# Key ranking started in the query projection at 12 tiles a unit, and four buffers for the second expert table

### What does this kernel compute?

```python
q = (xt @ w_pq).reshape(t, PK_HEADS, 2, PK_DQ // 2)
scores = jnp.einsum('thpc,hpnc->thpn', q, sub_keys)
s1, i1 = lax.top_k(scores[:, :, 0], 16)
s2, i2 = lax.top_k(scores[:, :, 1], 16)
cand_s = (s1[..., :, None] + s2[..., None, :])      # 256 candidates a head
top_s, sel = lax.top_k(cand_s, 16)                  # idx from i1, i2
gates = jax.nn.softmax(top_s, axis=-1)
pre = jnp.einsum('tkd,td->tk', expert_u[idx], x)
act = jax.nn.gelu(pre, approximate=False) * gates
out = jnp.einsum('tk,tkd->td', act, expert_v[idx])
```

### Which lines change?

- A unit of ranking takes 12 tiles instead of 8. The first two units move to the second half of the query projection (8 of its tiles a unit, called at 12 points), so the first `weigh` comes at the first tiles of the first table and the last at its tile 200 instead of 160. The scratch of the ranking moves elsewhere.
- The stage of the second table has four buffers, and ACT and DVE fill them two tiles ahead of their use. The `gated` multiply moves ahead of the tile.
- Rows fetched from the second table go into four buffers of half rows instead of two. Two of them lie over activations of the second table's experts, so its second half is run in another order of blocks (4 to 7, 0 to 3, 8 to 31).
- The fetched rows are consumed at other tiles: those of the first table at tiles 2 to 140 (before 2 to 127), those of the second at 147 to 253 (before 136 to 250). The loads that prepare the fetches are issued by ACT 8 rounds (of 4 tiles) later.

```diff
-UNIT_TILES = 8
+UNIT_TILES = 12
+LAST_WEIGH = WEIGH_TILES * (WEIGHINGS - 1) + GATE_TILES
+SECOND_ORDER = ((0, 4, 4), (4, 8, -4), (8, G_BLOCKS, 0))
+AHEAD = 2
+FEW_SLOTS = 4
...
-            FEW_ROUND = WEIGHINGS * WEIGH_ROUNDS + 4
+            FEW_ROUND = LAST_WEIGH // 4 + 2
...
-                        hold(act, "act", lo_used, T_V + v - 1)
-                    act.activation(stage[:, c % 2:c % 2 + 1, 0:MANY], experts[:, ds(4 * i + c, 1), :],
-                                   ACT.Copy).then_inc(stage_hi_ready, 1)
...
+            def stage_chunk(v, r, c, first=False):
+                if not first:
+                    hold(act, "act", lo_used, T_V + v - 3)
+                act.activation(stages[c][:, 0:MANY].unsqueeze(1), experts[:, ds(4 * r + c, 1), :],
+                               ACT.Copy).then_inc(stage_hi_ready, 1)
...
+            def query_tile(u, k):
+                n = PQ_CHUNKS + UNIT_TILES * 2 // 3 * u + 2 * (k // 3) + k % 3
+                if k % 3 < 2:
+                    rest_tile(dve, *tile_at(T_PQ, 0, 4, n)[:3])
+                    if n % 2 == 1:
+                        take_query(n // 2 - 1, (n // 2 - 1) % 2)
+
+            dve.wait_ge(scores_ready, TB)
+            for u in range(WEIGH_UNITS):
+                choose(u, lambda k: query_tile(u, k))
+            rest_tile(dve, *tile_at(T_U, 0, 4, 0)[:3])
+            take_query(PQ_CHUNKS - 1, 1)
+            weigh(0)
+            dve.wait_ge(scores_ready, 8)
+            for w in range(1, WEIGHINGS):
+                with dve.Fori(0, WEIGH_UNITS) as u:
+                    choose(WEIGH_UNITS * w + u, lambda k: expert_tile(w, u, k))
                 weigh(w)
...
-            FEW_U_FROM, FEW_U_TO, FEW_V_FROM, FEW_V_TO = 2, 127, 136, 250
+            FEW_U_FROM, FEW_U_TO, FEW_V_FROM, FEW_V_TO = 2, 140, 147, 253
...
             def value_tile(half, i, c):
                 v = CHUNKS * half + 4 * i + c
-                dve.wait_ge(stage_hi_ready, v + 1)
-                dve.tensor_tensor(stage[:, c % 2:c % 2 + 1, MANY:2 * MANY], experts[:, ds(4 * i + c, 1), :],
-                                  stage[:, c % 2:c % 2 + 1, 0:MANY].bitcast(F32), ALU.subtract).then_inc(stage_lo_ready, 1)
                 rest_tile(dve, T_V + v, c % RAW, c % SPLIT)
+                if v + AHEAD < 2 * CHUNKS:
+                    stage_rest(v + AHEAD)
...
-                    if n >= 1:
+                    slot, _ = few_slot(n, q)
+                    m = 2 * (n - FEW_STEPS) + q
+                    if m >= FEW_SLOTS:
+                        pool.wait_ge(few_done, 2 * n + q - FEW_SLOTS + 1)
+                    elif m >= 2:
+                        pool.wait_ge(stage_lo_ready, CHUNKS + 14)
+                    elif n >= 1:
                         pool.wait_ge(few_done, 2 * n + q - 1)
-                    pool.indirect_dma_start(few_rows[:, q * TILE:(q + 1) * TILE], None,
...
+                    pool.indirect_dma_start(few_slots[slot], None, ...
```

More of the change, by code:

```diff
@@ L171, in build @@
         ids = small[:, 0:2 * P].bitcast(U32).rearrange("p (q u r) -> p q u r", q=2, u=PK_HEADS)
-        few_sum = small
+        stages = [stage[:, 0, 0:2 * MANY], stage[:, 1, 0:2 * MANY], act_pair[:, 0, 0:2 * MANY], act_pair[:, 1, 0:2 * MANY]]
         def region(start, *shape):
@@ L205, in build, with few_slot @@
         ones_ready = sem("ones_ready")
+        def few_slot(n, q):
+            if n < FEW_STEPS:
+                return q, n + 1
+            m = 2 * (n - FEW_STEPS) + q
+            return m % FEW_SLOTS, m // FEW_SLOTS + 1 + (FEW_STEPS if m % FEW_SLOTS < 2 else 0)
         def hold(eng, name, s, value):
@@ L443, in build @@
         scores_quad = region(28672, 4, 2, TB, 2 * P)
[L444 to L450, removed]
+        key_in, key_work = region(26624, 2, P), region(26880, 2, P)
+        cand, cand_work = region(27136, TOPK, TOPK), region(27392, TOPK * TOPK)
+        picked = region(27648, 2, TOPK, TOPK)
+        key_top, key_index = region(28160, 2, TOPK), region(28192, 2, TOPK).bitcast(U32)
+        key_index_f = region(28224, 2, TOPK)
+        best, best_index = region(28256, TOPK), region(28272, TOPK).bitcast(U32)
+        best_index_f, ranks_f = region(28288, TOPK), region(28320, 2, TOPK)
         best_all = region(22528, 16, TOPK)
@@ L480, in build @@
                                                         sem("few_read"))
-        few_rows_in, x_few_ready, few_landed = sem("few_rows_in"), sem("x_few_ready"), [sem(f"few_landed{b}") for b in range(2)]
+        few_rows_in, x_few_ready, few_landed = sem("few_rows_in"), sem("x_few_ready"), [sem(f"few_landed{b}") for b in range(FEW_SLOTS)]
         few_done, few_pre, few_gelu = sem("few_done"), sem("few_pre"), sem("few_gelu")
@@ L574, in _, with value_block @@
             v_tiles = v_table.rearrange("(p c) (h f) -> h c p f", c=CHUNKS, h=2)
-            def value_block(j, half=0):
+            def value_block(j, half=0, moved=0):
                 for k in range(RAW):
                     n, slot, _, _ = tile_at(T_V + CHUNKS * half, j, RAW, k)
-                    load_tile(sp, n, slot, v_tiles[half][ds(j * RAW + k, 1)].rearrange("a p f -> (a p) f"))
+                    load_tile(sp, n, slot, v_tiles[half][ds((j + moved) * RAW + k, 1)].rearrange("a p f -> (a p) f"))
             for tb in range(TB):
@@ L592, in _ @@
                 value_block(G_BLOCKS - 2 + buf)
-            with sp.Fori(0, G_BLOCKS) as m:
-                value_block(m, half=1)
+            for start, stop, moved in SECOND_ORDER:
+                with sp.Fori(start, stop) as m:
+                    value_block(m, half=1, moved=moved)
             stream(T_PLE, w_ple, 0, 1)
@@ L818, in _ @@
                 act.activation(gates3[:, units], gates3[:, units], ACT.Exp).then_inc(gates_exp, 1)
-                expert_round(WEIGH_ROUNDS * (w + 1) - 1)
-            FEW_ROUND = WEIGHINGS * WEIGH_ROUNDS + 4
-            with act.Fori(WEIGHINGS * WEIGH_ROUNDS, FEW_ROUND) as i:
+                if w > 0:
+                    expert_round(WEIGH_ROUNDS * w)
+                if w < WEIGHINGS - 1:
+                    with act.Fori(WEIGH_ROUNDS * w + 1, WEIGH_ROUNDS * (w + 1)) as i:
+                        expert_round(i)
+            FEW_ROUND = LAST_WEIGH // 4 + 2
+            with act.Fori(LAST_WEIGH // 4, FEW_ROUND) as i:
                 expert_round(i)
@@ L843, in _, with value_round @@
                 expert_round(i)
-            def value_round(half, i, first=False):
-                if half == 0:
-                    hold(act, "act", gated, i + 1)
+            def stage_chunk(v, r, c, first=False):
[3 more added lines that the diff above has]
+                               ACT.Copy).then_inc(stage_hi_ready, 1)
+            def value_round(half, i, here, following, first=False):
                 for c in range(4):
                     v = CHUNKS * half + 4 * i + c
-                    if not (first and c < 2):
-                        hold(act, "act", lo_used, T_V + v - 1)
-                    act.activation(stage[:, c % 2:c % 2 + 1, 0:MANY], experts[:, ds(4 * i + c, 1), :],
-                                   ACT.Copy).then_inc(stage_hi_ready, 1)
                     round_tile(act, T_V + v, c % RAW, c % SPLIT, T_V // RAW + CHUNKS // RAW * half + i)
@@ L857, in value_round @@
                         gelu_chunk(CHUNKS - 2 + c, c)
[L859 to L864, removed]
+                    if c < 4 - AHEAD:
+                        stage_chunk(v + AHEAD, here, c + AHEAD)
+                    elif following is not None:
+                        if half == 0 and c == 4 - AHEAD and i is not G_BLOCKS - 1:
+                            hold(act, "act", gated, i + 2)
+                        stage_chunk(v + AHEAD, following, c + AHEAD - 4)
+            act.wait_ge(gated, 1)
+            for c in range(AHEAD):
+                stage_chunk(c, 0, c, first=True)
+            value_round(0, 0, 0, 1, first=True)
+            with act.Fori(1, G_BLOCKS - 1) as i:
+                value_round(0, i, i, i + 1)
+            value_round(0, G_BLOCKS - 1, G_BLOCKS - 1, SECOND_ORDER[0][2])
+            with act.Fori(0, 3) as i:
+                value_round(1, i, i + 4, i + 5)
+            value_round(1, 3, 7, 0)
             act.wait_ge(few_pre, 1)
             act.activation(few_act[:], few_act[:], ACT.Gelu).then_inc(few_gelu, 1)
-            with act.Fori(FEW_GELU_ROUND, CHUNKS // 8) as i:
-                value_round(1, i)
+            with act.Fori(4, 7) as i:
+                value_round(1, i, i - 4, i - 3)
+            value_round(1, 7, 3, 8)
+            with act.Fori(8, CHUNKS // 8) as i:
+                value_round(1, i, i, i + 1)
             act.wait_ge(stage_lo_ready, CHUNKS + CHUNKS // 2)
@@ L871, in _ @@
             act.dma_start(p_rows, p_t).then_inc(p_landed, 16)
-            with act.Fori(CHUNKS // 8, CHUNKS // 4 - 1) as i:
-                value_round(1, i)
+            with act.Fori(CHUNKS // 8, G_BLOCKS - 1) as i:
+                value_round(1, i, i, i + 1)
```

(74 more changed lines are left out.)

21 lines of the change are left out of this document (10 added, 11 removed).

### Where does the old version spend its time?

How to read it: one execution, slowest core, us unless ns; L and a number is a source line. 1 busy time by engine, 2 the same in 40 slices (tenths; PEclk the granted TensorE clock), 3 DMA queues, 4 the chain that set the end, 5 groups by cost and what they waited for, 6 DMA issues and landing times.

```text
span 2222.1 us, 38375 instructions
## 1 busy us (share of the span) xinstructions
PE 2093.5 (94%) x12266; PEld 1886.0 (85%) x12266; DVE 1651.4 (74%) x2501; ACT 1066.5 (48%) x1445; POOL 751.5 (34%) x423
## 2 busy tenths in 40 slices
PE   7999999979999999999999999999999998898997
PEld 7888878978888888888899899989898988888875
DVE  6885777965557888888865567888888777777755
ACT  6543665234445444444444444545454444444454
POOL 0121000000000788888888821223322233333000
PEclk9999997999999999999999999999999999999998
DMA  5754558035555777777787767999998788888554
GB/s 193 254 187 160 189 180 313 1 137 194 180 171 170 186 191 187 191 190 189 189 211 210 217 208 266 334 335 342 335 331 304 253 283 284 305 293 283 171 175 138
DMA packets 171859, 496.19 MB, mean 223 GB/s; under 512 B 48625, under 2 KB 49041, under 8 KB 169873
## 3 DMA queue, kind: packets, MB, share of 16 engines
q1 hardware_dynamic: 117056, 413.39, 57.0%
q0 software_dynamic: 51200, 67.25, 11.0%
q10 hardware_dynamic: 3536, 14.78, 1.9%
HBM read 476.31 MB, written 19.04 MB: 223 GB/s over the span
## 4 chain that ended last, share of the span: by engine, by line
PE 60%; DVE 14%; DMA 11%; DVEq 6%; issue 5%; ACT 4%; ACTq 0%; SPq 0%
PE ps L249 18%; PE ps L254 10%; PE ps L1826 8%; DMA arena<-in_v_table,few_index 7%; PE ps L275 5%; PE ps L269 5%; PE ps L270 5%; DVE lo L229 4%; PE ps L1831 4%; DMA arena<-in_u_table,few_index 3%; ACT hi L223 3%; DVEq L1280 2%; DVE gate_in_sb L1397 1%; DVE arena L1392 1%; PE ps L351 1%
## 5 line engine op out<-in xcount | busy, mean ns | idle before, releaser
L229 DVE TENSOR_TENSOR lo<-raw,hi 128x1024 fp32r<-128x1024 f32 x724 | 891.3, 1235 | 357.8 <-ACT hi L223 318.2
L223 ACT ACTIVATE hi<-raw 128x1024 fp32r<-128x1024 f32 x724 | 762.7, 1055 | 620.6 <-PE ps L249 359.8
L249 PE MATMUL ps<-act_pair,hi 128*128 128x448 f32 (+1 forms) x2816 | 657.5, 376 | 11.7 <-issue 5.9
L1569 POOL DMA_INDIRECT gate_map<-gate_in_sb x256 | 486.9, 1902 | 434.2 <-DVEq L1356 356.5
L249 PEld LDWEIGHTS ps<-act_pair,hi 128*128 128x128 f32 x2816 | 506.3, 190 | 63.0 <-ACT hi L223 7.4
L1826 PE MATMUL ps<-stage,hi 128*128 128x448 f32 x2048 | 474.0, 374 | 42.5 <-DVE stage L1431 41.1
L1826 PEld LDWEIGHTS ps<-stage,hi 128*128 128x128 f32 x2048 | 371.0, 191 | 78.5 <-DVE stage L1431 50.2
L254 PEld LDWEIGHTS ps<-act_pair,lo 128*128 128x128 f32 x2816 | 365.9, 191 | 58.7 <-DVE lo L229 46.2
L254 PE MATMUL ps<-act_pair,lo 128*128 128x224 f32 (+1 forms) x2816 | 384.7, 279 | 16.3 <-DVE lo L229 14.7
L1831 PEld LDWEIGHTS ps<-stage,lo 128*128 128x128 f32 x2048 | 272.7, 194 | 7.2
L1831 PE MATMUL ps<-stage,lo 128*128 128x224 f32 x2048 | 272.1, 276 | 0.0
(11 more groups left out here) (244 smaller groups left out, 1306.6 us busy)
## 6 DMA issues: line engine op xcount, KB each, us to landing
raw<-in_expert_u SPq DMA_DIRECT2D x256, 512.0 KB
raw<-in_v_table SPq DMA_DIRECT2D x256, 512.0 KB
raw<-in_w_in_cols SPq DMA_DIRECT2D x64, 512.0 KB
raw<-in_w_in_rows SPq DMA_DIRECT2D x48, 512.0 KB
raw<-in_w_out SPq DMA_DIRECT2D x32, 512.0 KB
raw<-in_w_pq SPq DMA_DIRECT2D x32, 512.0 KB
raw<-in_w_gate SPq DMA_DIRECT2D x32, 512.0 KB
gate_map<-stage SPq DMA_DIRECT2D x1, 14336.0 KB, 41.2
```

The source lines that it names most:

```text
L223: act.activation(hi[:, use, :], raw[:, slot, :], ACT.Copy).then_inc(hi_ready, 1)
L229: dve.tensor_tensor(lo[:, use, :], raw[:, slot, :], hi[:, use, :].bitcast(F32), ALU.subtract).then_inc(lo_ready, 1)
L249: mm = pe.matmul(first_tokens(out_ap), hi[:, use, d8 * P:(d8 + 1) * P], first_tokens(act_pair[:, d, :]), start=(d == 0), stop=False)
L1569: pool.indirect_dma_start(gate_map, bass.IndirectOffsetOnAxis(ap=place[0:n, unit, r:r + 1], axis=0), gates_out[0:n, unit, r:r + 1], None, ...
```

### How fast was the old version?

| what | value |
|---|---|
| time, median of 3 runs | 2223.75 us (2223.36 to 2226.78) |
| the profiled execution's own time | 2223.96 us, span 2222.1 us |
| PE busy | 2093.5 us (94%) |
| DVE busy | 1651.4 us (74%) |
| ACT busy | 1066.5 us (48%) |
| POOL busy | 751.5 us (34%) |
| DVE busy in 700 to 1100 us (first table, ranking) | 345.14 us of 400 |
| DVE busy in 1100 to 1200 us (first table, ranking over) | 64.57 us of 100 |
| DVE busy in 1400 to 1700 us (second table, first half) | 259.50 us of 300 |
| DVE busy in 1700 to 2080 us (second table, second half) | 285.02 us of 380 |

### What happened to the run time?

Faster: a run takes 4.5% less time than it did.

The changed kernel takes 2123.36 us (median of 4 runs, 2122.47 to 2128.66) against 2224.19 us of the kernel before on the same chip: a ratio of 0.955, 95% interval 0.9532 to 0.9567. The profiled execution took 2123.82 us, its span is 2122.0 us, 100.1 us less than the 2222.1 us of before.

The account below looks back on a forecast made before the run. PE was taken to bound both tables, losing time to late `lo` tiles and the second table's stage chain; 28 - 8 + 13 + 29 = 62 us less gave about 2162 us, range 2143 to 2190 us.

Parts of the forecast that it names:

- First table: Ranking units spread over 12 tiles: 2.60 us for 200 tiles instead of 2.78 us for 160, 28 us less.
- PE's best pace: PE where DVE has only the plain tiles, in the first table: 39 tiles in 100 us, 2.56 us a tile.
- Query projection and late loads: Two ranking units in the query projection cost some 5 us, later loads for the fetches another 3 us.
- Second table, first half: DMA, already 94% busy at 335 GB/s, soon meets a faster PE: 2.58 us a tile, 13 us less.
- Second table, second half: Staging two tiles ahead and four row buffers remove both waits: 2.62 us a tile, 29 us less.
- The way to slower: DVE holds both tables' pace; ranking delays the query projection, late loads stall the first table's end: about 2235 us, chance 0.06.

### Why was the prediction right in direction and 39 us short?

The forecast was 2162 us, 62 us less, with a range of 2143 to 2190 us; measured were 2123.36 us, 101 us less, 20 us below that range. The main cause of the gain is that DVE was no longer late for PE, in two places of nearly equal size: spreading a ranking unit over 12 tiles was worth 39.6 us (with 8 tiles a unit put back, the kernel took 2162.91 us), and the additional buffers for the fetched rows were worth 47.9 us (with two put back alone, it took 2171.30 us). Staging ahead with four buffers was worth 7.3 us (2130.67 us with two put back alone). The direction and these places were foreseen. The steps that failed are sizes: the gain was put 15 us too low in the first table and 5 and 12 us too low in the two halves of the second, and 8 us of costs were taken off that did not come.

**First table, forecast 28 us, measured 42.6 us.** The mechanism was right and the size wrong. The step that failed took DVE's busy share as its load: 86% busy was to become 80%, and 2.60 us a tile was to be left for 200 tiles. They took 2.52 us a tile, so this term alone is 200 x 0.08 = 16 us off. With 8 tiles a unit put back the table took 694.0 us, so all but 4 us of the 42.6 us lie in the 12 tiles. DVE had no time to spare at 8 tiles a unit. The ranking is a chain of short operations, and the program drains DVE between most of them; of one unit of 23.05 us DVE was busy 20.24 us, and less than half a us of the rest ended with a wait for another engine. PE needs 8 x 2.52 = 20.2 us for the same tiles. At 12 tiles the same work fits into PE's pace, 30.12 us against 30.2 us, and no loss is left, with DVE 84% busy at 700 to 1100 us, where it had been 86% busy. The Trainium skill, "Perfetto Trace Analysis", section "Identifying the Most-Contended Engine", calls the occupancy of the vector engine a fair measure of how near it is to its limit. Here the trace differs: DVE was the limit at 86.6% (8 tiles a unit, 800 to 900 us), and it was not at 88.7% (changed kernel, first half of the second table).

**PE's best pace, read from counted matmuls.** The forecast divided the matmuls of 100 us by 8 and took 2.56 us a tile as PE's best. No record is missing: the traces of both kernels hold 2048 `hi` matmuls for each table, 8 for each of its 256 tiles. But the stretch of the kernel before that was read as free of ranking, 1100 to 1200 us, still held the end of the last unit. Starts of `hi` on its timeline:

```profile
1105.97 1.80 PE L249 MATMUL ps<-act_pair,hi 128*128 128x448 f32 x8
...
1109.78 1.89 PE L249 MATMUL ps<-act_pair,hi 128*128 128x448 f32 x8 [0.69 <-ACT hi L223]
...
1112.40 1.80 PE L249 MATMUL ps<-act_pair,hi 128*128 128x448 f32 x8
...
1114.92 1.80 PE L249 MATMUL ps<-act_pair,hi 128*128 128x448 f32 x8
```

One tile takes 3.81 us, the next 2.62 us, and from there on 2.52 us. In the second table one stretch stood for a whole half: 2.85 us a tile makes 364.8 us for the second half, where it took 369.7 us. So the floor was set too high and one of the losses too low.

**Query projection and late loads, forecast 8 us lost, measured none.** The two units of ranking that moved into the query projection left it at 94.9 us (94.8 before). While ACT issues the 17 loads that prepare the fetches, PE waits 5.7 us, as it did before (5.9 us). That these loads now come only some eight tiles ahead of their use cost nothing more.

**Second table, first half, forecast 13 us, measured 17.6 us.** The forecast saw DMA, 94% busy, as the next limit and left 2.58 us a tile. DMA did not stop PE: it went from 335 to 348 GB/s at the same busy share, ACT waited 100.1 us for raw tiles, and the buffers between kept PE's waits in this half at 2.2 us. Two stage buffers put back alone cost 6.5 us of the gain. About 9 us came neither from the stage nor from the row buffers (335.0 us with both put back, 344.2 us before). The trace of the kernel before points to the order of DVE's work, here the multiply by the map's gates (L1385), the use of a fetched row (L1392) and the subtract for the stage (L1431):

```profile
1447.41 1.08 DVE L1385 TENSOR_TENSOR arena<-arena,gate_in_sb 128x896 f32<-128x896 f32 x1
1448.41 1.22 DVE L1392 CUSTOM_DVE_ANT_0 arena<-arena 128x1024 f32<-128x1024 f32 x1
...
1449.56 0.38 DVE L1431 TENSOR_TENSOR stage<-arena,stage 128x224 fp32r<-128x224 f32 x1
...
1449.99 1.88 PE L1826 MATMUL ps<-stage,hi 128*128 128x448 f32 x8 [0.29 <-DVE stage L1431]
```

Where the multiply and the use of a row stand one behind the other, the stage comes late, and a block of four tiles takes about 10.6 us or more. By the schedule that is so in 21 of the 32 blocks before, and in 15 with stage and rows both put back; the other 17 blocks of that kernel took 10.05 us in the median. Two blocks of the kernel before took 12.6 and 14.6 us, with DVE standing before a row. Consuming the first table's rows at the old pace did not bring the 9 us back (330.1 us), but that run had four stage buffers. No run had the old place of the gate multiply, or the old pace of the rows with two stage buffers, so the cause of this part is read from traces and not shown.

**Second table, second half, forecast 29 us, measured 40.9 us.** That the waits would go was right; the forecast's order of the causes was not. It named the chain from PE over ACT's copy and DVE's subtract back to PE through two stage buffers, made longer by rows. That the fetched rows of this table had two buffers is the cause, and the stage was where it showed: with the stage four deep and the rows two deep, the second half took 376.2 us and PE waited for `lo` instead; with the rows four deep and the stage two deep it took 333.0 us. The number of buffers that is needed follows from one round of a buffer. Use, fetch and landing take some 10.3 us with two buffers, and at PE's pace the half asks for a half row every 1.66 x 2.52 = 4.2 us: two buffers allow 8.4 us a round, three 12.5 us. Three buffers gave the whole gain (329.3 us), four no more. The kernel before asked for a half row every 1.78 tiles, 4.5 us, so its two buffers were short by less; this fits its 369.7 us, against 373.4 us with stage and rows both put back. Beyond the waits, 29.3 us of PE for the stage, the slowdown had a second part that the forecast did not name, the clock. It was granted at 0.97 on average in this half before and at 0.99 after; an estimate from these means is 369.7 x 0.03 - 328.8 x 0.01 = 8 us of the 40.9 us.

**The way to slower** (DVE's load, not the buffers, holds both tables) was half right about the first table and wrong about the second. DVE did hold the first table at 8 tiles a unit. In the second table it was 89% busy in the first half and 84% in the second with PE at its pace, and that was enough.

### What carries over to other kernels?

To see whether a helper engine keeps up, measure the time from one repetition of its loop to the next and set it against the pace of the engine that it feeds; a chain of short dependent operations can fill an engine that the profile shows at 86% busy. For a ring of buffers, compare one round of a buffer (use, refill, landing) with the time between uses times the number of buffers: while the round is the longer of the two, another buffer pays, and after that it does not. Here the third buffer brought 47 us and the fourth nothing. Before a deeper buffer is put where PE is seen to wait, follow the wait to the engine that was late, because with that buffer made deep alone the wait can move to the next thing that the late engine makes, as it moved here from the stage to `lo`.

### What did the runs show of the hardware?

A wait costs PE more than its length. With two row buffers put back, after a wait of 2.16 us that ended at 1813.47 us the next eight `lo` matmuls took 1.85 us and the eight `hi` matmuls behind them 2.73 us, where they take 1.05 and 1.79 us otherwise, 1.7 us more in all. The granted clock of that kernel in the wait, behind it and later (us; busy and count of PE, PEld, DVE, ACT, POOL; clock, DMA share, GB/s):

```profile
1811.00:1813.00 2.00, 0.31 (x2) 0.00 (x0) 2.00 (x2) 1.15 (x2) 0.45 (x1) 1.00 0.84 266
1814.00:1817.00 3.00, 3.00 (x12) 2.80 (x11) 2.09 (x3) 0.96 (x2) 0.22 (x1) 0.50 0.59 179
1818.00:1821.00 3.00, 3.00 (x23) 2.88 (x22) 2.81 (x5) 1.94 (x3) 1.29 (x1) 1.00 0.93 292
```

The clock stands at 1.00, 2.4 GHz, in the wait, at 0.50, 1.2 GHz, right behind it, and at 1.00 again afterwards. By the Trainium skill, "TensorE: Matmul & The Clock Gate", Part 1, the gate passes either half of the pulses or all of them, and the lower level comes after idle time. The trace agrees: it shows these two levels here, the lower one right behind the wait.

DMA moved 348 to 351 GB/s in stretches of the second table at 94 to 96% busy, with the raw tiles arriving late for ACT (100.1 us of waits in the first half), and PE kept its pace. A DMA share of 95% alone did not make the kernel wait for DMA.

Going from two buffers to three for the fetched rows took away all of PE's repeated gaps in the second half of the second table. The Trainium skill, "Perfetto Trace Analysis", section "Optimization Strategy", says that a gap repeating on the engine that should be full can mean too few buffers for the next tile. The 21 waits of PE for `lo`, 32.3 us, that two row buffers brought agree with it, though the buffers that were too few were the rows' and not those of the `lo` that PE waited for.
